# HGRN2 layers of a decoder trunk: fewer visits to the recurrence within the projections, and another order in the drain

## Chip, cores and metric

The kernel runs on one core of a Trainium2 chip. The metric is the time of one execution on the device in microseconds (us). Engines are called as in the profile: PE is TensorE (PEld its weight loads), DVE VectorE, ACT ScalarE, POOL GpSimd, SP SyncE, which issues the loads of weights.

## What is computed

The reference is a trunk of four residual layers over 512 tokens of 1024 features. Layers 0 and 3 are HGRN2 (a gated linear recurrence), layer 1 is dilated attention, layer 2 a spatial gating. All of the change lies in the HGRN2 layers:

```python
def hgrn2_mixer(h, w_in, lower_bound, o_norm_w, w_out):
    q, f, inp_v, g = jnp.split(h @ w_in, 4, axis=-1)
    q = jax.nn.silu(q)
    k = (1.0 - lb) * jax.nn.sigmoid(-f)
    log_f = jnp.logaddexp(jnp.log(lb), jnp.log1p(-lb) + jax.nn.log_sigmoid(f))
    ...
    def chunk_step(state, inp):
        qc, kc, vc, lc = inp
        b = jnp.cumsum(lc, axis=-2)
        decay = jnp.exp(jnp.where(causal, b[..., :, None, :] - b[..., None, :, :], NEG_BIG))
        scores = jnp.einsum('bhtk,bhsk,bhtsk->bhts', qc, kc, decay)
        o = scores @ vc + jnp.einsum('bhtk,bhkv->bhtv', qc * jnp.exp(b), state)
        state = jnp.exp(b_last)[..., None] * state + jnp.einsum('bhsk,bhsv->bhkv', kc * jnp.exp(b_last - b), vc)
        return state, o
    ...
    o = rms_norm(o, o_norm_w)
    return (o * jax.nn.silu(g)) @ w_out
```

There are eight heads of 128 features, all in float32.

## The kernel before

Every product with a weight is made of three multiplies, each operand being split into a high and a low part (hi by ACT, `split_hi`, L1274; lo by DVE, `split_lo`, L1777). `feature_step` (L642) and `token_step` (L650) issue the three for one of eight slices of the 1024 features; a step below is one such triple, of 512 columns.

An HGRN2 layer is `layer_a` on PE (L793), ACT (L1376), DVE (L1905) and POOL (L588). `iterations` (L420) calls its body ten times. Body i projects head i (`proj`, bodies 0 to 7), mixes head i - 1 (`mix`, bodies 1 to 8) and ends head i - 2 (`end`, bodies 2 to 9). The engines run their bodies in program order and meet at semaphores alone.

On PE a full body is 32 steps (`ks`): the chunks f, q, v and g of head i, eight steps each (L990 to L1002). Between the steps stand visits to the recurrence of head i - 1, placed by the table `steps` (L975):

- `turn_v` (step 1): v is transposed, four products; ACT copies it out to `a_vt` (L1401).
- `turn_o` (step 3): the normed output of head i - 2 is transposed, four products; DVE's `into_y` multiplies it by the gate into `y` (L2071).
- `scores` (step 6): own and pair scores (`own_and_pairs`, L819) and three quad levels (`quad_scores`, L852 and L838), 104 small products. Level r waits for DVE's far queries of level r (`far_queries`, `farthest_queries`, L1982 and L1995). DVE masks the results (`keep`, L2022 to L2041); ACT copies the farthest blocks (`keep_blocks`, L1427) and spreads the windows (`spread_windows`, L1414).
- `turn_k` (step 21): k, after POOL has moved it (`move_keys`, L599), is transposed, three products; ACT copies it to `a_kt` (L1473).
- `states` (step 23): the three state products (L870). DVE's `carry` (L2049, L2053) makes the states of them.
- `values` (step 27): scores by v and queries by states (L881, L883); ACT squares the output (L1492), DVE sums and norms it (`o_squares` L2059, `o_norm` L2067).

In the last projecting body (i = 7, `last_proj`) the g chunk is held back: three of its steps run as `gate_bank(0..2)` at steps 24 to 26, the other five in the drain. Body 8, the drain (L950), mixes the last head while the output projection begins: `first_tile` to `last_tile` are its steps for tokens 0 to 127, 128 to 255 and so on (`wide`, L701). A step k of it needs head k's y split by ACT and DVE (`split_y`, L1366 and L1835), and the first one four chunks of the output weight; tile 1 needs DVE's product of the gate with its sigmoid (`gate`, L1921) to free the bank; tiles 2 and 3 use the banks of the scores. Body 9 turns and gates the last output.

Within a body the order on the other engines is that of the code: ACT from L1384 to L1495, DVE from L2090 to L2120 in the drain and from L2122 to L2173 in a projecting body. Loads of weights go round in four buffers (`raw`); SP issues a load when DVE has split the chunk that lay there (L507).

Of the kernel before, what the change touches and what calls it, by code (L numbers as in the profile page):

```python
# [22 lines left out]
P = 128  # L23
# [128 lines left out]
def build(nc, x, norm_w, a_w_in, a_lower_bounds, a_o_norm_w, a_w_out, b_w_in, b_q_norm_w, b_k_norm_w,  # L152
# [10 lines left out]
    with ctx:  # L163
# [477 lines left out]
        def _(pe):  # L641
# [151 lines left out]
            def layer_a(n, idx):  # L793
                H0 = HEADS * idx

                def body(j, par, proj, mix, end):
# [153 lines left out]
                    if mix and not proj:  # L950
                        scores()
                        turn_v()
                        gate_bank(3, 4, 5, 6, 7)
                        first_tile(0, 1)
                        second_tile(0, 1)
                        first_tile(2)
                        second_tile(2)
                        first_tile(3)
                        second_tile(3)
                        first_tile(4)  # L960
                        second_tile(4)
                        first_tile(5)
                        turn_k()
                        second_tile(5)
                        turn_o()
                        states()
                        last_tile(0, 1, 2)
                        values()
                        third_tile(0, 1, 2)
                        first_tile(6)  # L970
                        second_tile(6)
                        second_half(3, 4)
                        return

                    steps = {}  # L975
                    if mix:
                        steps[1] = [turn_v]
                        steps[6] = [scores]
                        steps[21] = [turn_k]
                        steps[23] = [states]  # L980
                        steps[27] = [values]
                    if last_proj:
                        for k in range(3):
                            steps[24 + k] = [lambda k=k: gate_bank(k)]
                    if end:
                        steps.setdefault(3, []).append(turn_o)
                    if end and not mix:
                        for k in (KT - 3, KT - 2):
# [284 lines left out]
        def _(act):  # L1273
# [102 lines left out]
            def layer_a(n, idx):  # L1376
                H0, A0, per = HEADS * idx, ACC0[n], len(A_PARTS)

                def body(j, par, proj, mix, end):
# [17 lines left out]
                    if mix:  # L1397
                        act.wait_ge(vT_ready, h + 1)
                        if later:
                            act.wait_ge(o_ready, h)  # L1400
                        nc.scalar.activation(a_vt, turn[0][:].rearrange("p (t c) -> p t c", t=TT),  # L1401
                                             ACT.Copy).then_inc(vT_done, 1)
                    def root(of):
# [28 lines left out]
                    if mix and not proj:  # L1432
                        freed_y(0, 1, 2)
                        gate_sigmoid()
                        freed_y(3, 4, 5)
                        keep_blocks()
                        root(h - 1)
                        split_out(n, (4,))
                        spread_windows()
                    if proj:  # L1440
# [26 lines left out]
                        else:  # L1467
                            split_chunks(IN0[n], per, j if par == 0 else j + 1, 1 - par, (0, 1), a_ring)
                    if mix:
                        act.wait_ge(kT_ready, h + 1)  # L1470
                        if later:
                            act.wait_ge(kv_ready, h)
                        nc.scalar.activation(a_kt, spare[:, 0:3 * P].rearrange("p (t c) -> p t c", t=3),  # L1473
                                             ACT.Copy).then_inc(kT_done, 1)
# [301 lines left out]
        def _(dve):  # L1776
# [128 lines left out]
            def layer_a(n, idx):  # L1905
# [6 lines left out]
                def body(j, par, proj, mix, end):  # L1912
# [177 lines left out]
                    if mix and not proj:  # L2090
# [3 lines left out]
                        split_y(n, 1)  # L2094
                        spread_before()
                        taken(2)
                        keep(0)
                        split_y(n, 2)
                        keep(1)
                        taken(3)  # L2100
                        keep(2, 3, 4)
                        gate()
                        split_y(n, 3)
# [5 lines left out]
                        o_squares(h - 1)  # L2109
                        split_y(n, 4)  # L2110
                        split_y(n, 5)
# [14 lines left out]
                    if end:  # L2126
                        into_y()
                    if not proj:
                        return
# [23 lines left out]
                    pair_products()  # L2153
                    if mix:
                        carry()
                    if last_proj:
                        split_lo_out(n, 1)
                    else:
# [375 lines left out]
```

## Time and profile before

| what | before |
|---|---|
| median of 3 runs | 1358.35 us (1357.95 to 1358.61) |
| the profiled execution | 1358.48 us |
| its span, first to last instruction | 1356.7 us |
| PE busy | 1342.5 us (99%) |
| PEld busy | 1118.4 us (82%) |
| DVE busy | 924.3 us (68%) |
| ACT busy | 689.0 us (51%) |
| POOL busy | 145.1 us (11%) |
| mean granted clock of PE | 0.999 |

The page shows one profiled execution. A line of a timeline has the start from the beginning of the span, the length, the engine, the line of the code, the instruction, what it writes and reads, how many like it are merged, and in brackets how long the engine was idle before it and what ended that. Multiplies are pipelined: one of 512 columns is shown as some 0.39 us long, and the next one starts before it ends, so spacing is read from start to start. Line numbers are those of the kernel before.

### The profile page before, as it was taken

The page shows a single profiled execution, that of the slowest core. Times are in us where ns is not written, and L with a number is a line of the kernel's source. Part 1 is how long each engine was busy: PE and PEld are TensorE (multiplying, and loading weights), DVE is VectorE, ACT ScalarE, POOL GpSimd, SP SyncE. Part 2 cuts the span into 40 slices and gives each one's busy share as a digit, 9 for nine tenths or more (in the row PEclk, how much of TensorE's full clock was granted, in tenths as well). Part 3 has the DMA queues.
Part 4 walks back from the last instruction along what each step waited for, and adds up shares of the span by engine and source line. Part 5 has one row for each costly group of instructions (what it writes and reads, how often), then busy time and mean ns, then how long its engine had stood idle before and what let it go on. Part 6 is the DMA issues. An engine that isn't in the chain of part 4 may idle for free.

```text
span 1356.7 us, 22180 instructions
## 1 busy us (share of the span) xinstructions
PE 1342.5 (99%) x8759; PEld 1118.4 (82%) x8759; DVE 924.3 (68%) x1659; ACT 689.0 (51%) x1226; POOL 145.1 (11%) x224
## 2 busy tenths in 40 slices
PE   9999998999999999999999999999999999999999
PEld 7888887888888888888888887788888888888877
DVE  7777778663757676666676676766657477777772
ACT  6445455353555565656565656643434245454550
POOL 2422332000000000000000000000000022422220
PEclk9999999999999999999999999999999999999999
DMA  6322233422222222222222131432323322232311
GB/s 192 94 79 78 63 94 94 117 78 78 78 79 79 78 78 78 79 78 78 79 72 85 53 91 45 121 87 58 103 85 95 107 79 79 64 93 79 94 47 62
DMA packets 211688, 113.62 MB, mean 84 GB/s; under 512 B 3743, under 2 KB 209889, under 8 KB 211586
## 3 DMA queue, kind: packets, MB, share of 16 engines
q1 hardware_dynamic: 211202, 112.02, 28.6%
q8 instruction: 70, 1.15, 0.4%
q14 instruction: 32, 0.26, 0.1%
q0 software_dynamic: 384, 0.20, 0.1%
HBM read 110.10 MB, written 2.10 MB: 83 GB/s over the span
## 4 chain that ended last, share of the span: by engine, by line
PE 93%; DVE 4%; ACT 1%; issue 1%; DMA 0%; SPq 0%; ACTq 0%; DVEq 0%
PE ps L647 38%; PE ps L662 37%; PE scores L662 4%; PE ps L1090 2%; PE ps L1074 2%; PE ps L1030 2%; PE scores L1058 1%; PE ps L1058 1%; PE ps L881 1%; DVE w_lo L1779 1%; PE scores L852 1%; PE scores L870 1%; PE ps L676 1%; PE ps L883 1%; PE ps L807 1%
## 5 line engine op out<-in xcount | busy, mean ns | idle before, releaser
L647 PE MATMUL ps<-op_hi,w_hi 128*128 128x512 f32 (+1 forms) x800 | 314.5, 393 | 0.9 <-DVE op_lo L1822 0.9
L647 PE MATMUL ps<-op_lo,w_hi 128*128 128x512 f32 (+1 forms) x800 | 305.7, 382 | 0.0
L647 PE MATMUL ps<-op_hi,w_lo 128*128 128x512 f32 (+1 forms) x800 | 305.1, 381 | 0.0
L662 PE MATMUL ps<-w_hi,op_hi 128*128 128x512 f32 (+1 forms) x728 | 293.9, 404 | 2.5 <-DVE op_lo L1837 1.5
L662 PE MATMUL ps<-w_lo,op_hi 128*128 128x512 f32 (+1 forms) x728 | 282.6, 388 | 0.0
L662 PE MATMUL ps<-w_hi,op_lo 128*128 128x512 f32 (+1 forms) x728 | 282.2, 388 | 0.0
L1779 DVE TENSOR_TENSOR w_lo<-raw,w_hi 128x1024 fp32r<-128x1024 f32 x200 | 245.8, 1254 | 16.8 <-ACT w_hi L1276 15.3
L1276 ACT ACTIVATE w_hi<-raw 128x1024 fp32r<-128x1024 f32 x200 | 203.1, 1052 | 21.6 <-PE ps L662 11.2
L647 PEld LDWEIGHTS ps<-op_lo,w_hi 128*128 128x128 f32 x800 | 150.5, 188 | 30.3
L647 PEld LDWEIGHTS ps<-op_hi,w_hi 128*128 128x128 f32 x800 | 150.8, 189 | 27.6 <-DVE op_lo L1822 1.1
L647 PEld LDWEIGHTS ps<-op_hi,w_lo 128*128 128x128 f32 x800 | 151.1, 189 | 26.1
L662 PEld LDWEIGHTS ps<-w_hi,op_hi 128*128 128x128 f32 x728 | 136.9, 188 | 33.2 <-issue 5.5
L599 POOL TENSOR_TENSOR scratch<-scratch 128x256 f32<-128x256 f32 x48 | 37.4, 779 | 1151.5 <-DVE scratch L1955 1019.2
L662 PEld LDWEIGHTS ps<-w_lo,op_hi 128*128 128x128 f32 x728 | 136.7, 188 | 28.6
L662 PEld LDWEIGHTS ps<-w_hi,op_lo 128*128 128x128 f32 x728 | 137.2, 188 | 23.6 <-issue 0.2
L1539 ACT ACTIVATE scratch<-scratch 128x256 f32<-128x256 f32 (+1 forms) x128 | 61.7, 486 | 41.5 <-DVE scratch L2250 41.4
L2197 DVE COPY scratch<-ps 128x256 f32<-128x256 f32 x32 | 13.5, 420 | 70.0 <-ACT scratch L1589 70.0
L1585 ACT ACTIVATE scratch<-ps 128x256 f32<-128x256 f32 x32 | 12.2, 381 | 92.8 <-PE ps L662 92.8
L1522 ACT ACTIVATE scratch<-ps,vec 128x512 f32<-128x512 f32 x48 | 39.3, 853 | 23.7 <-PE ps L1030 22.9
L1844 DVE TENSOR_TENSOR xt<-xt,ps 128x512 f32<-128x512 f32 (+1 forms) x27 | 17.7, 665 | 37.4 <-PE ps L662 37.4
L1308 ACT ACTIVATE y<-xt 128x1024 f32<-128x1024 f32 x16 | 17.0, 1060 | 43.9 <-DVE xt L1844 40.1
L1492 ACT ACTIVATE scratch<-ps 128x512 f32<-128x512 f32 x16 | 9.6, 600 | 58.2 <-PE ps L883 58.2
(228 smaller groups left out, 1947.0 us busy)
## 6 DMA issues: line engine op xcount, KB each, us to landing
raw<-in_b_w_in SPq DMA_DIRECT2D x80, 512.0 KB, 3.9
raw<-in_a_w_in SPq DMA_DIRECT2D x64, 512.0 KB, 4.2
raw<-in_c_w_in SPq DMA_DIRECT2D x24, 512.0 KB, 4.2
raw<-in_a_w_out SPq DMA_DIRECT2D x16, 512.0 KB, 4.1
raw<-in_b_w_out SPq DMA_DIRECT2D x8, 512.0 KB, 3.9
raw<-in_c_w_out SPq DMA_DIRECT2D x8, 512.0 KB, 4.9
xt<-in_x SPq DMA_DIRECT2D x4, 512.0 KB, 7.3
y<-in_norm_w SPq DMA_DIRECT2D x3, 512.0 KB, 4.5
```

The lines of the kernel that those rows point to most:

```text
L599: nc.gpsimd.tensor_tensor(k, k, totals(par, m, 2)[:, :, 1].unsqueeze(2).to_broadcast([P, nb, m]), ALU.mult).then_inc(keys_moved, 1)
L647: last = nc.tensor.matmul(bank, a, b, start=(k == 0 and p == 0), stop=(k == KT - 1 and p == 2))
L662: last = nc.tensor.matmul(bank, a, b, start=(k == 0 and p == 0), stop=(k == KT - 1 and p == 2))
L1030: last = nc.tensor.transpose(turn[b % 2][:, t * P:(t + 1) * P], of, ident[:])
L1058: last = nc.tensor.matmul(slot_half(slot_banks[w][e], k)[:, to], b_qk[head, 2 * g, tile], b_qk[head, 2 * g + 1, keys], start=True, stop=True)
L1074: last = nc.tensor.transpose(turn[e][:, at:at + P], b_s[w % 2][:, k, e, key:key + P], ident[:])
L1090: last = nc.tensor.matmul((obank, spare)[stream][head, t * P:(t + 1) * P], v[:, head], b_p[w][:, e, at:at + P], start=(c == 0 or at == key ...
L1276: nc.scalar.activation(w_hi[:, ring], raw[:, slot], ACT.Copy).then_inc(hi_done, 1)
L1522: nc.scalar.activation(to, of, ACT.Copy, scale=vec[:, col:col + 1]).then_inc(qkT_done, 1)
L1539: nc.scalar.activation(p, p, ACT.Exp, bias=b_m[:, 2 * u + e:2 * u + e + 1], accum_out=b_l[:, 2 * u + e:2 * u + e + 1]).then_inc(e_done, 1)
L1779: nc.vector.tensor_tensor(w_lo[:, ring], raw[:, slot], w_hi[:, ring].bitcast(F32), ALU.subtract).then_inc(lo_done, 1)
L1844: nc.vector.tensor_tensor(xt[:, t, cols], xt[:, t, cols], bank, ALU.add).then_inc(x_new, 1)
```

## The change

In the ordinary bodies PE turns v and k in one visit (step 17), turns the output right before the states (step 20) and makes the values at step 25. ACT's copy of v moves from the start of the body to behind the q sigmoid, and that of k follows it, both ahead of the split of the next head's first two chunks. DVE's `into_y` moves from the start of the body to behind `carry`; in the last projecting body the split of the second output chunk moves ahead of `carry`.

In the drain the scores move behind `turn_v` and the five gate steps. ACT takes the root of head 6's output ahead of `keep_blocks`. DVE makes the gate product, two more splits of y and the squares of head 6's output ahead of the masking, and two further splits of y between the maskings.

```diff
--- before.py
+++ after.py
@@ -948,9 +948,9 @@
                             quad_scores(r)
 
                     if mix and not proj:
-                        scores()
                         turn_v()
                         gate_bank(3, 4, 5, 6, 7)
+                        scores()
                         first_tile(0, 1)
                         second_tile(0, 1)
                         first_tile(2)
@@ -974,17 +974,15 @@
 
                     steps = {}
                     if mix:
-                        steps[1] = [turn_v]
+                        steps[17] = [turn_v, turn_k]
+                        steps[20] = [turn_o, states] if end else [states]
+                        steps[25] = [values]
                         steps[6] = [scores]
-                        steps[21] = [turn_k]
-                        steps[23] = [states]
-                        steps[27] = [values]
                     if last_proj:
                         for k in range(3):
-                            steps[24 + k] = [lambda k=k: gate_bank(k)]
-                    if end:
-                        steps.setdefault(3, []).append(turn_o)
+                            steps.setdefault(24 + k, []).append(lambda k=k: gate_bank(k))
                     if end and not mix:
+                        steps[3] = [turn_o]
                         for k in (KT - 3, KT - 2):
                             steps[3].append(lambda k=k: wide(n, k, (2, 3)))
                     for ks in range(len(A_PARTS) * KT):
@@ -1394,12 +1392,21 @@
 
                     if mix and proj:
                         gate_sigmoid()
-                    if mix:
+
+                    def v_out():
                         act.wait_ge(vT_ready, h + 1)
                         if later:
                             act.wait_ge(o_ready, h)
                         nc.scalar.activation(a_vt, turn[0][:].rearrange("p (t c) -> p t c", t=TT),
                                              ACT.Copy).then_inc(vT_done, 1)
+
+                    def k_out():
+                        act.wait_ge(kT_ready, h + 1)
+                        if later:
+                            act.wait_ge(kv_ready, h)
+                        nc.scalar.activation(a_kt, spare[:, 0:3 * P].rearrange("p (t c) -> p t c", t=3),
+                                             ACT.Copy).then_inc(kT_done, 1)
+
                     def root(of):
                         act.wait_ge(oms_done, of + 1)
                         if not static(of) or of > 0:
@@ -1430,11 +1437,12 @@
 
                     last_proj = static(i) and i == HEADS - 1
                     if mix and not proj:
+                        v_out()
                         freed_y(0, 1, 2)
                         gate_sigmoid()
                         freed_y(3, 4, 5)
+                        root(h - 1)
                         keep_blocks()
-                        root(h - 1)
                         split_out(n, (4,))
                         spread_windows()
                     if proj:
@@ -1464,14 +1472,13 @@
 
                         if last_proj:
                             split_out(n, (1,))
-                        else:
+                        if mix:
+                            v_out()
+                            k_out()
+                        if not last_proj:
                             split_chunks(IN0[n], per, j if par == 0 else j + 1, 1 - par, (0, 1), a_ring)
-                    if mix:
-                        act.wait_ge(kT_ready, h + 1)
-                        if later:
-                            act.wait_ge(kv_ready, h)
-                        nc.scalar.activation(a_kt, spare[:, 0:3 * P].rearrange("p (t c) -> p t c", t=3),
-                                             ACT.Copy).then_inc(kT_done, 1)
+                    if mix and not proj:
+                        k_out()
                     if mix and not proj:
                         freed_y(6)
                         split_out(n, (5, 6))
@@ -2092,23 +2099,20 @@
                         split_lo_out(n, 3)
                         split_y(n, 0)
                         split_y(n, 1)
+                        gate()
+                        split_y(n, 2)
+                        o_squares(h - 1)
+                        split_y(n, 3)
                         spread_before()
-                        taken(2)
-                        keep(0)
-                        split_y(n, 2)
-                        keep(1)
                         taken(3)
-                        keep(2, 3, 4)
-                        gate()
-                        split_y(n, 3)
+                        keep(0, 1, 2, 3, 4)
+                        split_y(n, 4)
+                        split_y(n, 5)
                         keep(5)
                         move_queries(5, a_q2[:, 0], h, prev, 3)
                         keep(6)
                         move_queries(6, a_q2[:, 0], h, prev, 4)
                         keep(7)
-                        o_squares(h - 1)
-                        split_y(n, 4)
-                        split_y(n, 5)
                         o_norm(h - 1)
                         into_y()
                         carry()
@@ -2123,9 +2127,9 @@
                         gate()
                     if proj:
                         split_lo_chunk(IN0[n], len(A_PARTS), j, par, 2, ring)
-                    if end:
-                        into_y()
                     if not proj:
+                        if end:
+                            into_y()
                         return
                     if mix:
                         if static(h) and h == 0:
@@ -2151,11 +2155,13 @@
                     products()
                     decays((5, 6))
                     pair_products()
+                    if last_proj:
+                        split_lo_out(n, 1)
                     if mix:
                         carry()
-                    if last_proj:
-                        split_lo_out(n, 1)
-                    else:
+                    if end:
+                        into_y()
+                    if not last_proj:
                         for c in (0, 1):
                             split_lo_chunk(IN0[n], len(A_PARTS), j if par == 0 else j + 1, 1 - par, c, a_ring)
                     move_queries(0, a_q[:, par], head, par, 0)
```

## Rows read from the trace of the kernel before

**Rows 1.** The page: the chain that ended last, share of the span by engine.

```profile
PE 93%; DVE 4%; ACT 1%; issue 1%; DMA 0%; SPq 0%; ACTq 0%; DVEq 0%
```

**Rows 2.** Waits of PE, whole run: waiter, releaser, us in total, times, longest.

```profile
PE scores L852 <- DVE scratch L1995: 3.2, 2, 1.7
```

**Rows 3.** Timeline of PE, drain of layer 0: start, us, instruction, count, idle before.

```profile
225.79 0.54 PE L819 MATMUL scores<-scratch 128*32 128x128 f32 x16
...
228.49 0.55 PE L852 MATMUL scores<-scratch 128*32 128x48 f32 x32 [1.71 <-DVE scratch L1995]
...
229.94 0.57 PE L838 MATMUL scores<-scratch 128*32 128x96 f32 x24 [0.91 <-DVE scratch L1995]
...
236.77 0.50 PE L662 MATMUL ps<-w_hi,op_hi 128*128 128x512 f32 x1 [0.87 <-DVE scratch L1921]
...
238.26 0.39 PE L662 MATMUL ps<-w_hi,op_hi 128*128 128x512 f32 x1
...
242.80 0.39 PE L662 MATMUL ps<-w_lo,op_hi 128*128 128x512 f32 x1
...
244.06 0.60 PE L892 MATMUL ps<-ident,scratch 128*128 128x128 f32 x4
```

**Rows 4.** Timeline of PE, drain of layer 3.

```profile
1296.20 0.54 PE L819 MATMUL scores<-scratch 128*32 128x128 f32 x16
...
1315.05 0.60 PE L892 MATMUL ps<-ident,scratch 128*128 128x128 f32 x4
```

**Rows 5.** Timeline of PE, ACT, POOL and DVE, an ordinary head of layer 0.

```profile
125.96 0.54 PE L819 MATMUL scores<-scratch 128*32 128x128 f32 x16
...
127.59 0.50 PE L647 MATMUL ps<-op_hi,w_hi 128*128 128x512 f32 x1
...
134.08 0.60 ACT L1463 ACTIVATE scratch<-ps 128x512 f32<-128x512 f32 x1 [0.38 <-PE ps L647]
...
127.83 1.32 POOL L599 TENSOR_TENSOR scratch<-scratch 128x256 f32<-128x256 f32 x2 [9.53 <-PE scores L838]
...
140.55 0.29 DVE L2049 COPY scratch<-scores 128x128 f32<-128x128 f32 x1 [2.77 <-PE scores L870]
```

**Rows 6.** Timeline of PE at visits: states alone, v alone, output with states.

```profile
112.41 0.83 PE L870 MATMUL scores<-scratch 128*128 128x128 f32 x6
...
113.00 0.47 PE L647 MATMUL ps<-op_hi,w_hi 128*128 128x512 f32 x1
...
121.54 0.60 PE L807 MATMUL ps<-ident,scratch 128*128 128x128 f32 x4
...
121.89 0.47 PE L647 MATMUL ps<-op_hi,w_hi 128*128 128x512 f32 x1
...
122.20 0.39 PE L647 MATMUL ps<-op_hi,w_lo 128*128 128x512 f32 x1
...
245.08 0.48 PE L662 MATMUL scores<-w_hi,op_hi 128*128 128x512 f32 x1
```

**Rows 7.** Timeline of DVE, last full head body and drain of layer 0.

```profile
206.65 0.75 DVE L2073 SCALAR_TENSOR_TENSOR y<-ps,vec,scratch 128x512 f32<-128x512 f32 x1
...
220.61 0.42 DVE L1955 TENSOR_TENSOR scratch<-scratch 128x256 f32<-128x256 f32 x1
...
222.26 0.29 DVE L2049 COPY scratch<-scores 128x128 f32<-128x128 f32 x1 [1.23 <-PE scores L870]
...
224.37 0.74 DVE L1973 TENSOR_TENSOR scratch<-scratch 128x256 f32<-128x256 f32 x1
...
229.81 2.78 DVE L1779 TENSOR_TENSOR w_lo<-raw,w_hi 128x1024 fp32r<-128x1024 f32 x2
...
232.51 1.70 DVE L1837 TENSOR_TENSOR op_lo<-y,op_hi 128x512 fp32r<-128x512 f32 x2
```

**Rows 8.** Windows: stretch, us, busy of PE, PEld, DVE, ACT, POOL, clock, DMA, GB/s.

```profile
243.00:250.00 7.00, 7.00 (x46) 6.18 (x45) 5.24 (x8) 3.62 (x5) 0.00 (x0) 1.00 0.08 22
...
1301.00:1315.00 14.00, 13.95 (x64) 11.27 (x59) 9.70 (x22) 9.74 (x21) 2.27 (x2) 0.90 0.26 75
```

## Prediction

> **What bounds the kernel now.** I read the page's list of busy times and the chain that ended last first: 93% of the span hangs on PE [rows 1], and PE is busy all but some 14 us of 1356.7. A change can only move the time where PE itself waits, or by taking instructions or switches out of its stream. The list of waits on PE then names the largest: the score visit waits for DVE's far queries [rows 2]. It happens twice in the whole run, once in each HGRN2 layer.
>
> The timeline shows where. In the drain of layer 0 the score visit of the last head starts at 225.79, right behind the values of the head before. Its second and third quad levels then wait 1.71 and 0.91 us for DVE (L1995), and the first step of tile 1 waits 0.87 us for the gate product of DVE [rows 3]. In layer 3 the same stretch runs from 1296.20 to 1315.05 [rows 4], and the granted clock falls to half in it (below).
>
> How long would that stretch be without waiting? One multiply per 0.227 us is PE's pace: 20 steps between 238.26 and 242.80 [rows 3]. Between the first score and the turn of the output stand: the score visit (1.63 in an ordinary head, from 125.96 to 127.59 [rows 5]), the turn of v (0.35, 121.54 to 121.89), 51 multiplies (5 gate steps, 6 steps of tile 0 and 6 of tile 1, 3 each: 11.58), the turn of k (0.25), and four switches between kinds of work at about 0.1 (the first plain multiply after a turn takes 0.31 in place of 0.23, 121.89 to 122.20 [rows 6], and the next ones a little more): 14.2 us. It took 18.27 us in layer 0 and 18.85 in layer 3, so 4.05 and 4.65, 8.7 us together, are waiting.
>
> **The change in the drain.** The scores go behind the turn of v and the five gate steps. The same instructions run; what counts is when PE's inputs come.
> DVE's chain in the last full head body decides it. Each body now runs its score visit about 0.9 us sooner after its start, since two turns of 0.35 + 0.1 come later. DVE's work hangs on that visit and on projections behind it, so the pair products (220.61) move to about 219.7, ending at 220.1. Then stand the split of one output chunk and the carry, in swapped order: 2.1 us together (222.26 to 224.37 [rows 7]). Before, DVE first waited 1.23 us for the states; now the split fills that time, and the states (three steps sooner in PE's order) are there when it ends. Into_y is moved into this chain: 0.67 us of DVE (0.75 us long, overlapping its neighbour, row 206.65). It stood before in DVE's idle time, so it is a real cost here: 220.1 + 2.1 + 0.7 = 222.9 in place of 224.37 for the move of the queries. The far queries take 5.44 us from there (224.37 to 229.81), so they end at 228.3. PE reaches the scores at 225.8 + 0.35 + 15 x 0.227 + 0.1 = 229.65, and the third level some 1.1 later: no wait at the scores.
>
> What is late next: tile 0 needs the low part of the first y and of four output chunks. DVE makes those behind the far queries: two chunk splits 2.70 (229.81 to 232.51) and a y split 0.85 (two in 1.70) [rows 7]: 228.3 + 3.55 = 231.85. PE is ready at 229.65 + 1.63 + 0.1 = 231.4. I take a wait of 0.45 per drain; the bounds are 0 (DVE 0.5 sooner) and 2 (DVE not sooner than now: 229.8 + 3.55 = 233.35). The gate product stands before the scores' masking in DVE's new order, right behind two y splits, and tile 1 finds it there. So a drain takes 14.2 + 0.45 = 14.65.
>
> Behind that the score results must still reach the states in time: five maskings (1.9 us with the waits in them now), y splits, a move, then on ScalarE, by the same drain's timeline, the copies of the blocks (1.5), one chunk split (1.0), the spread (1.25) and k (0.5). Worked out in order, k is out at about 240.3 and PE wants it at 240.7. POOL's two key moves (1.32 in an ordinary head, row 127.83 [rows 5]) have 8 us. I cost this at nothing; the cover is 0.4 us.
>
> **The change in the ordinary heads.** No instruction is removed; v and k are turned in one visit (14 times), and the output beside the states (12 times). What a join can save is one restart of the plain stream, 0.31 - 0.23 = 0.08. The trace has one such join already, the drain's turn of the output with the states: 244.06 to 245.08 [rows 6], 1.02 us, where the two apart take 0.35 and 0.59 (112.41 to 113.00). So 0.94 becomes 1.02, and most of the 0.08 goes back. Bounds 0 and 0.08 a join; I take 0.025, nearer the joined row: 26 x 0.025 = 0.65 us (0 to 2.1).
>
> The waits that come with it: ScalarE now copies v and k behind the q sigmoid, with the two weight splits of the next head queued behind (2.0 us, [rows 5]: sigmoid at 134.08, splits after). In a body's new order, PE ends the joint turn at 127.59 - 0.9 + 11 x 0.68 + 0.8 = 135.0; v is out at 135.3, k at 135.8, and the states come at 137.4: 1.6 us to spare. The splits end at 137.8 in place of 136.7; DVE takes them up behind the carry and into_y, at 140 in place of 141.5 (its carry waits 2.77 us for the states now, row 140.55 [rows 5], and the states come over 2 us sooner). PE comes to the next head's first step at 147.5 (a body is 27.2 us, as from this head's turn of v at 121.54 to the next one's). POOL's moved keys are ready at 129.2, 5 us before the turn. SP's loads follow DVE's splits, which come no later. So all of this costs nothing, and it is worth its 0.65.
>
> **The sum**, against the profiled execution (1358.48 us, 0.13 above the median): (18.27 + 18.85) - 2 x 14.65 + 0.65 = 8.5 us. 1358.5 - 8.5 = 1350.0.
>
> **Rivals.**
> (A) *DVE stays the bound.* Far queries, splits and y splits are one unbroken row of DVE work from 220 to 240. If the 1.5 us of head start doesn't come (into_y is new in it, and POOL's next keys run beside it), tile 0 waits 2 us in each drain: 8.5 - 3.1 = 5.4 us gained, 1353.1. For it: one row follows the other without a gap from 222.26 on [rows 7]. Against: the 1.23 us that DVE waits now are its own to win.
> (B) *The wait only moves.* The scores come 3.85 us later in PE's order against all that follows them; if masking, copies and spread take that much longer to reach the states, both drains give it back: 0.65 + 1 = 1.7 us gained, 1356.8. For it: only 0.4 us of cover. Against: DVE's new order puts two chunk splits and three y splits, which now delay the first masking, ahead of the scores' end.
> (C) *Slower: k comes late in every head.* Place: the states at step 20, behind ScalarE's in-order q sigmoid, v and k. Past the 1.6 us to spare, each further 0.1 us costs 1.4 us over 14 heads; it decides from 1.6 + 8.5/14 = 2.2 us. At 3 us late: 14 x 1.4 = 19.6 less 8.5, 1369. Against: the chunk splits stand behind k now, and nothing else of 2 us is queued there.
> (D) *Slower: the clock falls at the longer visits.* In layer 3 it fell behind the drain's waits: granted 0.90 over 1301 to 1315 [rows 8], so 1.4 us lost, the lower of the levels (1.2 against 2.4 GHz) for a part. If seven turns in a row, and the other small products soon after, did that in each of 14 heads, the price is 19.6: 1369.6; it decides from six falls. Against: around the present joint visit, and the seven products after it, the clock is 1.00 [rows 8].
> The Trainium skill (TensorE: Matmul & The Clock Gate, Part 4: PE-mode transpose) says that transposes don't count as busy in the way that engages the full clock. By that rule D would follow; the row at 1.00 does not bear it out for a visit of this size.
>
> **How the numbers follow.** Forecast 0.70 (1348.8 to 1351.5), A 0.17, B 0.07, C 0.03, D 0.01, the rest for a small loss in the drain. The low end takes the full 8.7 and half of the joins' bound: 1358.5 - 9.7 = 1348.8, rounded down to 1348.5; the high end reaches past A to 1353.7. A measurement of this kernel tells about 0.2% (2.7 us) from no change. Faster by more: forecast and A, with a part of B: 0.89. Within: 0.07. Slower: 0.04.
>
> **What would show it.** In the profile of the changed kernel, PE's waits at the score visits should be gone from the list, a wait of under 1 us for a split of y at tile 0 should be the largest in each drain, and the stretch from the drain's first gate step to the turn of the output should be about 14.3 us at clock 1.00 in both layers. The turn of v and k should take 0.68 us in an ordinary head, and the body 27.2 us as now, less 0.05. DVE's far queries should end before PE comes to the scores. Wrong would be: a wait at the states (B, C), one of 2 us at tile 0 (A), a clock below 1.00 in ordinary heads (D), or bodies shorter by more than 0.15 us, for then the joins are worth more than I say.

## The result, and the profile after

| what | before | after |
|---|---|---|
| median of 6 runs each | 1358.37 us (1357.86 to 1358.63) | 1348.62 us (1348.10 to 1349.18) |
| the profiled execution | 1358.48 us | 1348.63 us |
| its span | 1356.7 us | 1346.8 us |
| mean granted clock of PE | 0.999 | 1.000 |

The ratio is 0.9927, with an interval of 0.9916 to 0.9939: faster, by 9.75 us. The forecast was 8.4 us (1350.0), with a range from 1348.5 to 1353.7. The ratio on the time before gives 1348.4, just below the low end.

The page of the kernel after: PE's busy time and instructions, and the shares of the chain that ended last:

```profile
PE 1339.1 (99%) x8759; PEld 1118.0 (83%) x8759; DVE 923.1 (69%) x1659; ACT 687.2 (51%) x1226; POOL 145.3 (11%) x224
...
PE 96%; DVE 2%; ACT 1%; issue 1%; DMA 0%; SPq 0%; ACTq 0%; DVEq 0%
```

As many multiplies as before, and the chain hangs on PE for 96% in place of 93% [rows 1]. The list of PE's waits, from the top (waiter, releaser, us in total, times, longest):

```profile
PE ps L662 <- DVE op_lo L1844: 1.6, 2, 1.2
PE ps L683 <- DVE scratch L2505: 1.2, 1, 1.2
```

The score visit, first in the list before [rows 2], is gone from it. What is left lies in the opening (L683) and at the end of layer 1 (L662), which the change doesn't touch. PE's timeline in the two drains, layer 0 and layer 3 (start, us, instruction, count):

```profile
224.95 0.60 PE L807 MATMUL ps<-ident,scratch 128*128 128x128 f32 x4
...
228.89 0.54 PE L819 MATMUL scores<-scratch 128*32 128x128 f32 x16
...
230.52 0.50 PE L662 MATMUL ps<-w_hi,op_hi 128*128 128x512 f32 x1
...
239.17 0.60 PE L892 MATMUL ps<-ident,scratch 128*128 128x128 f32 x4
239.60 0.61 PE L870 MATMUL scores<-scratch 128*128 128x128 f32 x4
```

```profile
1290.94 0.60 PE L807 MATMUL ps<-ident,scratch 128*128 128x128 f32 x4
...
1305.16 0.60 PE L892 MATMUL ps<-ident,scratch 128*128 128x128 f32 x4
```

The drain's first visit is now the turn of v. From it to the turn of the output it is 239.17 - 224.95 = 14.22 us, and 1305.16 - 1290.94 = 14.22 in layer 3, in place of 18.27 and 18.85 [rows 3, 4]. No line of this stretch has a wait in brackets. The windows over both stretches (us, busy times, then the granted clock) show the clock at its upper level, where layer 3 had 0.90 before [rows 8]:

```profile
224.00:240.00 16.00, 16.00 (x175) 13.28 (x174) 13.66 (x32) 10.51 (x23) 4.49 (x7) 1.00 0.24 67
1290.00:1306.00 16.00, 16.00 (x175) 13.30 (x174) 13.65 (x32) 10.51 (x23) 4.47 (x7) 1.00 0.23 67
```

So the 9.9 us between the two spans can be laid out end to end, each between the same two places in both timelines (a drain from its first visit to the turn of the output):

| stretch | before | after | saved |
|---|---|---|---|
| start to the first turn behind the opening's projection (L759) | 21.90 | 21.51 | 0.39 |
| from there to layer 0's drain | 203.89 | 203.44 | 0.45 |
| layer 0's drain | 18.27 | 14.22 | 4.05 |
| from there to layer 3's drain | 1052.14 | 1051.77 | 0.37 |
| layer 3's drain | 18.85 | 14.22 | 4.63 |
| the rest | 41.65 | 41.64 | 0.01 |

8.7 of it is the drains. The first row stands ahead of every changed instruction, so it belongs to the run and not to the change; the eleven traces of this document reach that place anywhere between 20.96 and 21.90. An ordinary body, from score visit to score visit, took 153.23 - 125.96 = 27.27 us before ([rows 5] has its start) and takes 124.46 - 97.28 = 27.18. Bodies differ a little: over the five full ones in the middle of layer 0 the mean is 27.25 before and 27.19 after.

```profile
153.23 0.54 PE L819 MATMUL scores<-scratch 128*32 128x128 f32 x16
```

```profile
97.28 0.54 PE L819 MATMUL scores<-scratch 128*32 128x128 f32 x16
...
124.46 0.54 PE L819 MATMUL scores<-scratch 128*32 128x128 f32 x16
```

DVE's and POOL's timelines in layer 0's drain show why tile 0 finds its operands, and the last row is POOL's in the kernel before:

```profile
227.16 0.29 DVE L2002 TENSOR_TENSOR scratch<-scratch 128x128 f32<-128x128 f32 x1
227.37 2.35 DVE L1786 TENSOR_TENSOR w_lo<-raw,w_hi 128x1024 fp32r<-128x1024 f32 x2
229.64 1.29 DVE L1844 TENSOR_TENSOR op_lo<-y,op_hi 128x512 fp32r<-128x512 f32 x2
230.84 0.68 DVE L1928 TENSOR_TENSOR scratch<-ps,scratch 128x512 f32<-128x512 f32 x1
231.45 0.68 DVE L1844 TENSOR_TENSOR op_lo<-y,op_hi 128x512 fp32r<-128x512 f32 x1
```

```profile
230.76 1.84 POOL L599 TENSOR_TENSOR scratch<-scratch 128x256 f32<-128x256 f32 x2 [3.92 <-PE scores L838]
```

```profile
230.69 2.37 POOL L599 TENSOR_TENSOR scratch<-scratch 128x256 f32<-128x256 f32 x2 [2.86 <-PE scores L838]
```

The far queries end at 227.45. The two chunk splits behind them take 2.27 us from start to the next start (2.70 before [rows 7]) and the two y splits 1.29 for the pair (1.70 before). In the kernel before POOL's two key moves ran from 230.69 to 233.06, in the midst of the same four DVE instructions; they wait for the score visit (L838), which has moved, so that now they start at 230.76, when the four are all but done.

### The profile page after: what moved, and what is told of

Same layout as the page of the kernel before. It is cut to its first block, busy times and chain, and to the rows that moved or that the text cites. A ratio compares the mean times of both kernels' runs of the same rounds, so it can differ in the third digit from the quotient of the medians.

```text
span 1346.8 us, 22178 instructions
## 1 busy us (share of the span) xinstructions
PE 1339.1 (99%) x8759; PEld 1118.0 (83%) x8759; DVE 923.1 (69%) x1659; ACT 687.2 (51%) x1226; POOL 145.3 (11%) x224
## 4 chain that ended last, share of the span: by engine, by line
PE 96%; DVE 2%; ACT 1%; issue 1%; DMA 0%; SPq 0%; ACTq 0%; DVEq 0%
PE ps L647 39%; PE ps L662 38%; PE scores L662 4%; PE ps L1088 2%; PE ps L1072 2%; PE ps L1028 2%; PE ps L881 1%; PE scores L1056 1%; PE ps L1056 1%; PE scores L852 1%; PE ps L676 1%; PE ps L883 1%; PE scores L870 1%; PE scores L819 1%; PE ps L892 1%
## 5 line engine op out<-in xcount | busy, mean ns | idle before, releaser
L662 PE MATMUL ps<-w_hi,op_hi 128*128 128x512 f32 (+1 forms) x728 | 294.0, 404 | 1.6 <-DVE op_lo L1844 1.6
L662 PE MATMUL ps<-w_lo,op_hi 128*128 128x512 f32 (+1 forms) x728 | 282.6, 388 | 0.0
L662 PE MATMUL ps<-w_hi,op_lo 128*128 128x512 f32 (+1 forms) x728 | 282.2, 388 | 0.0
L662 PEld LDWEIGHTS ps<-w_hi,op_hi 128*128 128x128 f32 x728 | 136.9, 188 | 31.5 <-issue 5.5
L662 PEld LDWEIGHTS ps<-w_lo,op_hi 128*128 128x128 f32 x728 | 136.7, 188 | 28.6
L662 PEld LDWEIGHTS ps<-w_hi,op_lo 128*128 128x128 f32 x728 | 137.2, 188 | 23.8 <-issue 0.2
```

What stands on the lines that cost most here:

```text
L662: last = nc.tensor.matmul(bank, a, b, start=(k == 0 and p == 0), stop=(k == KT - 1 and p == 2))
```

## The experiments

My theory: the drains' waits are the gain; to get all of it takes PE's new drain order, DVE's new drain order, and DVE's earlier start from the last full body (its head start), which the heads' changes give; the joins, two visits made into one, are worth little. The rivals of each run stand in its expectation. All times are medians; each ratio is to the kernel before, run on the same chip.

**e1, the heads alone.** The kernel after with the drain's order of before, on PE (below), ACT and DVE.

```diff
                     if mix and not proj:
+                        scores()
                         turn_v()
                         gate_bank(3, 4, 5, 6, 7)
-                        scores()
```

> The changed order of the ordinary heads alone; the drain of PE, ScalarE and VectorE is as before. Theory (the two drains give 8.7 us because the scores stand later; the new order of the heads brings VectorE's far queries 1.5 us sooner and saves 0.9 us in the heads): the waits at the scores shrink by about 1.5 us in each drain, the wait for the gate product stays near 1 us, some 1354 us, and with shorter waits the clock may stay at 1.00 in layer 3. Rival 1 (the order of the heads is worth its joins alone): waits at the scores as before, 1357.5 us. Rival 2 (the head start does it all): no wait left at the scores, 1350 us.

Measured: 1353.31 us (1353.12 to 1353.91), 0.9965 [0.9952, 0.9978]. PE's waits:

```profile
PE scores L838 <- DVE scratch L2002: 2.2, 2, 1.1
PE ps L662 <- DVE scratch L1928: 1.7, 2, 0.9
```

Both kinds of wait are there again: the scores for the far queries, and tile 1 for the gate product. The first is smaller, 2.2 us in place of 3.2 [rows 2] and the 1.8 of this row of before:

```profile
PE scores L838 <- DVE scratch L1995: 1.8, 2, 0.9
```

The second is some 0.9 us in each drain, as in layer 0 before [rows 3]. The drains take 16.54 us each. So the heads' changes alone are worth about half, mostly because DVE gets to the far queries sooner; which of them gives how much of that head start was not run apart. With the scores early, POOL's key moves are early too, and DVE's splits are as long as in the kernel before:

```profile
227.42 2.78 DVE L1786 TENSOR_TENSOR w_lo<-raw,w_hi 128x1024 fp32r<-128x1024 f32 x2
230.12 1.70 DVE L1844 TENSOR_TENSOR op_lo<-y,op_hi 128x512 fp32r<-128x512 f32 x2
```

```profile
228.30 2.37 POOL L599 TENSOR_TENSOR scratch<-scratch 128x256 f32<-128x256 f32 x2 [1.41 <-PE scores L838]
```

**e2, the drain alone.** The kernel before with the drain's new order, on PE (below), ACT and DVE.

```diff
                     if mix and not proj:
-                        scores()
                         turn_v()
                         gate_bank(3, 4, 5, 6, 7)
+                        scores()
```

> The changed order of the drain alone; the ordinary heads are as before. Theory: no wait at the scores (far queries end at 229.9, PE comes at 230.7), but the splits and y splits behind them end at 232.8 to 233.4, where PE wants tile 0 at 231.4: a wait of 1.4 to 2.0 us there in each drain, 1352.4 to 1353.5 us. Rival (the place of the scores is enough, no head start is needed): no wait at tile 0 over 0.3 us, 1349.6 us.

Measured: 1355.01 us (1353.27 to 1355.80, 8 runs), 0.9976 [0.9965, 0.9986]. PE's waits, the windows over a part of layer 0's drain and over layer 3's, and multiplies of layer 0's tile 0:

```profile
PE ps L662 <- DVE op_lo L1837: 5.3, 4, 1.9
```

```profile
234.20:237.20 3.00, 3.00 (x7) 2.42 (x8) 2.93 (x7) 0.30 (x1) 0.00 (x0) 0.50 0.59 174
1295.00:1313.00 18.00, 16.08 (x178) 13.19 (x178) 15.80 (x36) 10.51 (x22) 4.67 (x8) 1.00 0.30 88
```

```profile
233.18 0.47 PE L662 MATMUL ps<-w_hi,op_hi 128*128 128x512 f32 x1 [1.94 <-DVE op_lo L1837]
...
234.75 0.63 PE L662 MATMUL ps<-w_hi,op_lo 128*128 128x512 f32 x1
235.18 0.63 PE L662 MATMUL ps<-w_lo,op_hi 128*128 128x512 f32 x1
```

Without the head start tile 0 waits for the y split: 1.94 us in layer 0. (The 5.3 us of the row hold 1.6 that the kernel after has too, in layer 1, so a drain has about 1.9.) This is rival A in pure form. Behind that wait the granted clock fell in layer 0: it is 0.50 from 234.20 to 237.20, the multiplies stand 0.43 apart there (234.75 to 235.18) where 0.23 is the pace, and the drain takes 18.11 us against 16.49 in layer 3: 1.6 us more. The two of the eight runs with a mean clock of 1.000 took 1353.27 and 1353.42, inside the expected range; the six with 0.999 took 1354.7 to 1355.8. The parts come near to adding up: e1 gives 4.8, and e2 in its two runs at full clock 4.8 (1358.11 before on that chip, 1353.3), together 9.6; the whole change gives 9.75.

**e3, PE's drain order without DVE's.** The kernel after, with ACT's and DVE's drain orders of before.

```diff
-                        gate()
-                        split_y(n, 2)
-                        o_squares(h - 1)
-                        split_y(n, 3)
                         spread_before()
+                        taken(2)
+                        keep(0)
+                        split_y(n, 2)
+                        keep(1)
                         taken(3)
...
+                        keep(2, 3, 4)
+                        gate()
+                        split_y(n, 3)
```

> The changed kernel with ScalarE's and VectorE's drain in the order of before (PE's scores still behind the gate steps). Theory: VectorE masks five times ahead of the gate product, which ends at 233.5, where PE is done with two steps of tile 0 at 231.9: a wait of 1.6 us at tile 1 in each drain, 1351.8 us. Rival (PE's order alone carries the gain): 1348.6 us. Rival (the turn of the output comes late too, since its root stands behind the copies of the blocks): 2 us more a drain, 1356.

Measured: 1352.41 us (1352.32 to 1352.60), 0.9958 [0.9943, 0.9973].

```profile
PE ps L662 <- DVE scratch L1928: 3.0, 2, 1.5
```

DVE's in-order queue has five maskings and a y split ahead of the gate product:

```profile
233.13 0.68 DVE L1928 TENSOR_TENSOR scratch<-ps,scratch 128x512 f32<-128x512 f32 x1
```

It starts at 233.13 in place of 230.84, and tile 1 waits 1.5 us for it in each drain. The theory held: the new order on DVE and ACT, which moves no work off any engine, is worth 3.8 of the 9.75 us. PE's list names DVE's gate product for 3.0 of it, and nothing of ACT's; the two engines were not run apart.

**e4, the visits apart.** The new places, each turn as a visit of its own.

```diff
-                        steps[17] = [turn_v, turn_k]
-                        steps[20] = [turn_o, states] if end else [states]
+                        steps[17] = [turn_v]
+                        steps[18] = [turn_k]
+                        if end:
+                            steps[19] = [turn_o]
+                        steps[20] = [states]
```

> The changed kernel with the four visits apart: v at step 17, k at 18, the output at 19, the states at 20. It measures what the 26 joins are worth. Theory (0.02 to 0.03 us a join, as the visits of the two traces show): 0.7 us lost, 1349.3 us, a body of 27.24 us in place of 27.18. Rival (a join saves a whole restart, 0.08): 2.1 us lost, 1350.7. Rival (a join saves nothing, and the 0.9 us that the heads gained has another cause): 1348.6.

Measured: 1348.29 us (1348.01 to 1348.45), 0.9920 [0.9906, 0.9935], the same as the kernel after within the intervals. The body is as short with the visits apart (124.29 - 97.13 = 27.16 us, and 27.16 in the mean of the same five):

```profile
97.13 0.54 PE L819 MATMUL scores<-scratch 128*32 128x128 f32 x16
...
124.29 0.54 PE L819 MATMUL scores<-scratch 128*32 128x128 f32 x16
```

So the third expectation held: joining visits saves nothing. What takes some 0.06 us off a body came with the new places; which property of them does it was not tried and stays open.

**e5, k late.** Rival C, brought about: v, k and the output are turned right before the states, which puts ScalarE's copies of v and k between PE and the states.

```diff
-                        steps[17] = [turn_v, turn_k]
-                        steps[20] = [turn_o, states] if end else [states]
+                        steps[20] = [turn_v, turn_k, turn_o, states] if end else [turn_v, turn_k, states]
```

> The changed kernel with the turn of v and k three steps later, in one visit with the turn of the output and the states (step 20). It prices the cover between k and the states, 1.65 us in the trace after. Theory: k is out 1.62 us after the visit begins, PE wants the states 1.12 us after (0.68 in the first head), so PE waits 0.5 us in 12 heads and 0.9 in 2, less 0.3 for fewer visits: 1355 to 1356.5 us. Rival (the copies are off the path there too): no wait, 1348.3 us.

Measured: 1356.76 us (1355.97 to 1357.32), 0.9990 [0.9981, 1.0000].

```profile
PE scores L870 <- ACT scratch L1406: 5.1, 14, 0.7
```

A wait in each of 14 heads, and 8.1 us lost to the kernel after, 0.58 a head, 0.36 of it listed as wait (5.1 / 14). In the timeline a full body takes 27.69 us, 0.50 more, and the first one of a layer 0.95 more, as expected; what didn't come is the 0.3 us less for fewer visits, which agrees with e4, and so the time lies above the expected 1355 to 1356.5. Rival C's mechanism is real; only its condition isn't met by the change. ScalarE's timeline of the kernel after (the copies of v and k) shows the margin:

```profile
134.38 0.60 ACT L1400 ACTIVATE scratch<-ps 128x512 f32<-128x512 f32 x1 [1.20 <-PE ps L807]
134.87 0.49 ACT L1407 ACTIVATE scratch<-ps 128x384 f32<-128x384 f32 x1
```

k is out at 135.36, and PE's states start at 137.02: 1.66 us to spare.

**e6, POOL busy beside DVE's splits.** The kernel after, and in each drain six more multiplies of 128 x 256 on POOL, between the far keys and the key moves. They are extra work and touch only a buffer that is free then.

```diff
                         next_keys(1)
+                        if static(par) and j * 2 + par == HEADS - 1:
+                            for c in range(6):
...
+                                nc.gpsimd.tensor_tensor(a_v[:, 0, 0:256], a_v[:, 0, 256:512], a_v[:, 0, 256:512],
+                                                        ALU.mult).then_inc(idle_done, 1)
                         pool.wait_ge(g_ready, head * G_STEPS + VISIT_ENDS[3])
```

> The changed kernel with six more multiplies of 128x256 on POOL in the last head of each layer, into a region that nothing reads any more, between its next keys and its wait for the scores. They run beside VectorE's chunk splits and y splits of the drain. Theory (the forecast wait at tile 0 failed because the splits were priced by rows in which POOL ran beside them, 2.70 and 0.85 us, while they took 2.27 and 0.6 after): the pair of splits takes 2.7 to 2.8 again, PE waits 0.3 to 0.6 us at tile 0 in each drain, 1349.2 to 1349.8 us. Rival (POOL doesn't matter to the splits; the wait was mis-placed otherwise): splits 2.35 as in the trace after, no wait, 1348.6 us.

Measured: 1351.80 us (1351.76 to 1352.01), 0.9947 [0.9930, 0.9963]. DVE, POOL and PE in layer 0's drain:

```profile
227.69 2.77 DVE L1793 TENSOR_TENSOR w_lo<-raw,w_hi 128x1024 fp32r<-128x1024 f32 x2
230.38 2.12 DVE L1851 TENSOR_TENSOR op_lo<-y,op_hi 128x512 fp32r<-128x512 f32 x2
```

```profile
226.82 7.35 POOL L633 TENSOR_TENSOR scratch<-scratch 128x256 f32<-128x256 f32 x6
```

```profile
231.57 0.47 PE L669 MATMUL ps<-w_hi,op_hi 128*128 128x512 f32 x1 [0.96 <-DVE op_lo L1851]
```

With POOL working beside them the chunk splits take 2.69 again, as in the kernel before, and the y splits 2.12 a pair in place of 1.29; tile 0 waits 0.96 us, and a drain takes 15.57 in place of 14.22. The direction was right and the size was low: I had expected a wait of 0.3 to 0.6 us and 1349.2 to 1349.8, and counted on the chunk splits alone to stretch.

**e7, the scores behind two gate steps.** The kernel after with the scores three steps sooner.

```diff
-                        gate_bank(3, 4, 5, 6, 7)
+                        gate_bank(3, 4)
                         scores()
+                        gate_bank(5, 6, 7)
```

> The changed kernel with the scores behind two gate steps of the drain in place of five; the other three stand behind the scores. Theory (the far queries end at 227.45 in the trace after, PE would come to the third level at 228.0): still no wait at the scores, 1348.6 us. Rival (all five steps are needed as cover): a wait at the scores up to 2 us in each drain, 1350 to 1352 us.

Measured: 1350.14 us (1350.00 to 1350.33), 0.9934 [0.9919, 0.9949]. DVE and POOL:

```profile
229.85 2.14 DVE L1845 TENSOR_TENSOR op_lo<-y,op_hi 128x512 fp32r<-128x512 f32 x2
```

```profile
228.97 2.47 POOL L599 TENSOR_TENSOR scratch<-scratch 128x256 f32<-128x256 f32 x2 [1.92 <-PE scores L838]
```

Both expectations missed. PE didn't wait at the scores, as the one had it, but the time rose, as the other had it, by another way: the drains take 14.85 and 14.87 us in place of 14.22, 1.3 us for the two. The earlier scores release POOL's key moves at 228.97, ahead of DVE's y splits, which then take 2.14 in place of 1.29.

**e8, the same with POOL held back.** e7, and in the drain POOL's key moves wait for the second y split.

```diff
                         next_keys(1)
+                        if static(par) and j * 2 + par == HEADS - 1:
+                            pool.wait_ge(y_lo, KT * 3 * idx + 2)
                         pool.wait_ge(g_ready, head * G_STEPS + VISIT_ENDS[3])
```

> The scores of the drain behind two gate steps, as in the run that took 1350.1 us, and POOL's two key moves of each layer's last head held until VectorE's second y split of the drain. Theory (that run lost its 0.64 us a drain because its earlier scores released POOL's moves into VectorE's y splits, a pair of which took 2.14 us in place of 1.29): the pair takes 1.29 us again, the stretch from the turn of v to the turn of the output is 14.2 us in both layers, 1348.6 us. Rival (the scores ahead of three gate steps cost by themselves): 14.85 us, 1350.1 us.

Measured: 1349.25 us (1348.67 to 1349.54), 0.9933 [0.9916, 0.9949]. DVE and POOL:

```profile
229.60 1.28 DVE L1847 TENSOR_TENSOR op_lo<-y,op_hi 128x512 fp32r<-128x512 f32 x2
231.45 0.69 DVE L1931 TENSOR_TENSOR scratch<-ps,scratch 128x512 f32<-128x512 f32 x1 [0.56 <-ACT scratch L1389]
```

```profile
230.97 1.32 POOL L599 TENSOR_TENSOR scratch<-scratch 128x256 f32<-128x256 f32 x2 [4.16 <-DVE op_lo L1847]
```

The y splits are back at 1.28, and the key moves alone take 1.32. The drains take 14.59 and 14.61 us: of the 0.64 us that e7 lost in a drain, 0.26 were POOL's. (The medians of the two come from different chips and by their ratios can't tell them apart; the stretches can.) The theory (14.2) and the rival (14.85) both missed. For the rest DVE's row names a cause, which no run isolates: the gate product waits 0.56 us for ScalarE's sigmoid, since the last gate steps now end behind the scores. So "behind all five gate steps" is the better place, and not for a wait at the scores.

**e9, the drain alone with POOL held back.** e2 with the wait of e8.

```diff
                         next_keys(1)
+                        if static(par) and j * 2 + par == HEADS - 1:
+                            pool.wait_ge(y_lo, KT * 3 * idx + 2)
```

> The changed order of the drain alone, as in the run that took 1353.3 to 1355.8 us, with the same hold on POOL. Theory: the pair of y splits takes 1.29 us in place of 2.13, so tile 0 waits 0.8 us less in each drain; 1351.6 us where the clock doesn't fall. What the clock does with a wait of 1 us in place of 1.9 behind the score visit is open: if its fall hangs on the length of that wait, the runs should lie close together. Rival (the wait is the missing head start alone): 1353.3.

Measured: 1352.18 us (1351.88 to 1352.51), 0.9955 [0.9940, 0.9970]. DVE's y splits, and PE's waits (1.5 of the 4.5 us are layer 1's again):

```profile
231.32 1.29 DVE L1839 TENSOR_TENSOR op_lo<-y,op_hi 128x512 fp32r<-128x512 f32 x2
```

```profile
PE ps L664 <- DVE op_lo L1839: 4.5, 4, 1.5
```

The wait at tile 0 falls from 1.9 to about 1.5 us a drain, with no instruction fewer. The drains take 15.82 and 15.73 us, 0.7 less than e2's 16.49 at full clock and near the 0.8 that I expected: the list has only the wait for the first of the two y splits, and the second one held up tile 0's next step. The time lies between the theory (1351.6) and the rival (1353.3). In none of its four runs did the mean clock leave 1.000.

No version beat the kernel after; e4 equals it.

## Why the prediction was right in its mechanism and short in its size

- **The unstalled drain.** 14.2 us forecast: 14.22 in both layers. What a drain took above that before, 4.05 and 4.65, was the gain: 4.05 and 4.63. The prediction called all of it waiting; in layer 3 some 1.4 of it was the lower clock behind the waits [rows 8], and it went with them.
- **DVE's head start.** Far queries were to end 2.5 us after the drain's first visit; they do (227.45 - 224.95). That the last body's 1.23 us wait turns into work, and into_y costs 0.7 of it, was right. PE was to be ready for tile 0 at 5.6 us after the first visit: 5.57.
- **The step that failed: "two chunk splits 2.70" and "a y split 0.85", and from them "a wait of 0.45 per drain".** No such wait came. The chunk splits run from 227.37 to 229.64, and one y split takes 0.68 (row 231.45): the low part is out at 230.32, 5.37 us after the first visit and not 6.05, and PE comes 0.2 later. The rows that I priced by [rows 7] had POOL's key moves beside them, which the score visit releases. I moved the score visit by 3.85 us in PE's order and followed all that waits for it except POOL's moves as neighbours of DVE; for these I only asked whether they are in time. e1, with the same head start and the moves early, has the long splits; e6 brings them and the wait back; and where POOL's moves alone are shifted (e8 against e7, e9 against e2) the y splits follow. The trace of before held the short price too: in layer 3, where the moves start at 1301.30 behind both chunk splits' starts, the two take 2.35 as listed, against 2.78 in layer 0 [rows 7].

```profile
1300.12 2.35 DVE L1779 TENSOR_TENSOR w_lo<-raw,w_hi 128x1024 fp32r<-128x1024 f32 x2
```

This step is 0.9 (2 x 0.45) of the 1.4 us by which the forecast was short; the opening and the joins, below, are the rest.

- **The joins.** 0.65 us forecast; the heads gave 0.82 (0.45 + 0.37), so the number is near, by luck. The reason was wrong: e4 has the same time without a join.
- **The opening.** 0.39 us of the profiled difference is none of the change's. My range had no room for it: its low end took the drains' full 8.7 and 1 us of joins, and nothing for the runs' own spread, which is 0.8 us before and 1.1 after, from the lowest to the highest of six.
- **The costs at nothing.** ScalarE's slack ahead of the states in a head: 1.6 forecast, 1.66 measured. The cover at the drain's states: 0.4 forecast; k is out at 239.16 (the row below, of ScalarE in the kernel after), and PE's states come at 239.60: 0.44. Both held, and e5 shows what the first would have cost.

```profile
238.67 0.49 ACT L1407 ACTIVATE scratch<-ps 128x384 f32<-128x384 f32 x1
```

- **The rivals.** A (2 us at tile 0) is what e2 does: it falls to the head start, as said. B didn't come. C didn't, by its 1.66 us of slack; forced in e5 it cost the lateness of k in each of 14 heads, as it was said to. D didn't: with 14 visits of seven turns the run's mean clock is 1.000.

## What to carry to other kernels

Price an instruction by a row in which its neighbours are those that it will have after the change; where a visit moves, list all that it releases, and ask of each not only whether it comes in time but beside what it will run. A visit moved on one engine gives its gain only if the in-order queue of the engine that it feeds is reordered with it (e3), and if that engine has the head start to arrive (e2). Read a price at every place where the instruction stands, since two that differ, like layer 0's and layer 3's chunk splits, point at a neighbour. A margin that the sum calls free, like the 1.66 us ahead of the states, is worth one run that spends it, since that shows whether the mechanism is the one you think.

## What the runs showed of the hardware

**POOL and DVE lengthen each other.** Two key moves on POOL take 1.32 us alone (e8) and 2.47 beside DVE's splits (e7); two y splits on DVE take 1.28 alone and 2.14 beside POOL. Single instructions show how. In e7 a chunk split, a key move and a y split start one inside the other; the last row is a key move alone, in e8:

```profile
228.72 1.22 DVE L1787 TENSOR_TENSOR w_lo<-raw,w_hi 128x1024 fp32r<-128x1024 f32 x1
229.85 1.11 DVE L1845 TENSOR_TENSOR op_lo<-y,op_hi 128x512 fp32r<-128x512 f32 x1
```

```profile
228.97 1.45 POOL L599 TENSOR_TENSOR scratch<-scratch 128x256 f32<-128x256 f32 x1 [1.92 <-PE scores L838]
```

```profile
230.97 0.62 POOL L599 TENSOR_TENSOR scratch<-scratch 128x256 f32<-128x256 f32 x1 [4.16 <-DVE op_lo L1847]
```

The chunk split, which came first, takes its 1.22. The move starts inside it and ends at 230.42, 0.48 behind the split's end at 229.94, where alone it takes 0.62. The y split starts inside the move and ends at 230.96, 0.54 behind the move's end, where alone it takes 0.68. So the one that comes second does nearly all of its work behind the other's end, and only some 0.14 us of it beside it. That is why of two chunk splits in e6 only the second one is lengthened, by about 0.4 (2.27 to 2.69 for the two): the first one started as early as POOL's multiply. The Trainium skill (SBUF — State Buffer, section "SBUF: two separate sides") says that the port pair which these two engines share is an exclusive lock, held for a whole instruction, and that a DVE operation with two operands in SBUF takes it against a GpSimd one that reads SBUF. These rows agree with the lock but for the 0.14 us. They agree with its condition too: in the kernel after, the gate product, which reads one operand from PSUM (`ps`), starts at 230.84 inside POOL's first move and takes no more than 0.68. The trace of before held the sign of it, which I didn't read: the key moves at 230.69 take 2.37 us, and 1.32 in a head [rows 5].

**The clock can fall behind one short wait.** In e2 a wait of 1.94 us, right behind the score visit's small products, was followed by the lower level of the clock (0.5 granted, 1.2 GHz), at a cost of 1.6 us, in the profiled run; by its mean clock (0.999) and its time so it was in six of eight runs. With 1.5 us in the same place (e9) it was in none of four. The length of the wait alone doesn't decide it. In the profiled run before, the clock fell in layer 3 [rows 8] behind waits of 1.49 (the row below) and 0.91 us, and not in layer 0 behind 1.71 and 0.91 [rows 3], where it is 1.00 from 231 to 240; and in e2's layer 3 it stayed at 1.00 behind a wait of 1.88.

```profile
1298.80 0.55 PE L852 MATMUL scores<-scratch 128*32 128x48 f32 x32 [1.49 <-DVE scratch L1995]
```

What else decides it stays open.
